# Key and value transfers issued from ScalarE's queue in a streaming encoder layer

**Profiler page.** One profiled execution on the slowest core, in us unless ns is written; L12 is line 12 of the kernel. 1 busy time (PEld: TensorE's weight loads), 2 busy tenths in 40 slices (PEclk: granted clock), 3 DMA queues, 4 the chain that ended last, 5 costly groups with the idle time before them and its releaser, 6 DMA issues.

```text
span 740.9 us, 7917 instructions; the slowest of 8 cores (726.5 to 740.9 us)
## 1 busy us (share of the span) xinstructions
PE 610.9 (82%) x2758; PEld 427.4 (58%) x2758; DVE 580.5 (78%) x572; ACT 403.8 (54%) x474; POOL 387.5 (52%) x223
## 2 busy tenths in 40 slices
PE   5146987888997979796979999999993999098995
PEld 4035766666765646474747776776642655055563
DVE  3999999996869785948497987887994687088883
ACT  4332222223777765857576564748670894166671
POOL 2254655763015454655465999999996000013364
PEclk9557989898999989898999999999996999699998
DMA  8993879797998886969687967768991896499991
GB/s 255 322 324 115 250 247 299 254 291 262 285 329 242 260 290 213 306 197 321 216 303 249 303 199 238 250 223 290 309 363 72 281 335 186 142 330 349 331 348 44
DMA packets 57486, 193.09 MB, mean 261 GB/s; under 512 B 10793, under 2 KB 11049, under 8 KB 56786
## 3 DMA queue, kind: packets, MB, share of 16 engines
q1 hardware_dynamic: 57446, 192.58, 79.8%
HBM read 191.22 MB, written 1.34 MB: 260 GB/s over the span
## 4 chain that ended last, share of the span: by engine, by line
POOL 25%; PE 22%; DVE 21%; issue 12%; DMA 9%; SPq 5%; ACT 4%; POOLq 0%; DVEq 0%; ACTq 0%
POOL acc L683 12%; POOL taps L677 10%; DVE ada_acc L899 9%; DMA w_raw<-in_w 9%; PE ps L1395 7%; DVE w_lo L886 5%; PE ps L1425 4%; SPq L597 3%; ACT w_hi L705 2%; PE ps L1312 2%; PE ps L1220 2%; PE ps L1412 2%; POOL mg L690 2%; PE ps L1201 2%; DVE sq L1057 2%
## 5 line engine op out<-in xcount | busy, mean ns | idle before, releaser
L886 DVE TENSOR_TENSOR w_lo<-w_raw,w_hi 128x1024 fp32r<-128x1024 f32 x226 | 316.5, 1439 | 82.7 <-ACT w_hi L705 82.3
L705 ACT ACTIVATE w_hi<-w_raw 128x1024 fp32r<-128x1024 f32 (+1 forms) x242 | 244.9, 1046 | 151.7 <-DMA w_raw<-in_w_kv 68.7
L666 POOL TENSOR_TENSOR gate_acc<-gate_acc,w_raw 128x1024 f32<-128x1024 f32 x30 | 92.9, 3105 | 120.6 <-ACT w_raw L714 120.5
L899 DVE SCALAR_TENSOR_TENSOR ada_acc<-w_raw,c_silu,ada_acc 128x512 f32<-128x512 f32 x112 | 124.2, 1169 | 1.0 <-DMA w_raw<-in_w 0.8
L1395 PE MATMUL ps<-w_hi,h_hi 128*74 128x512 f32 (+1 forms) x288 | 117.3, 407 | 1.9 <-DVE w_lo L886 1.8
L1395 PE MATMUL ps<-w_hi,h_lo 128*74 128x512 f32 (+1 forms) x288 | 113.7, 395 | 0.0
L1395 PE MATMUL ps<-w_lo,h_hi 128*74 128x512 f32 (+1 forms) x288 | 113.4, 394 | 0.0
L683 POOL TENSOR_TENSOR acc<-taps,acc 128x296 f32<-128x296 f32 x58 | 86.5, 1491 | 0.0
L677 POOL TENSOR_TENSOR taps<-ext,conv_w 128x296 f32<-128x296 f32 x62 | 73.7, 1190 | 4.7
L690 POOL TENSOR_TENSOR mg<-mg_a,mg_b 74x512 f32<-74x512 f32 x4 | 18.6, 4657 | 108.7 <-DVE mg_b L1142 108.7
L642 POOL TENSOR_TENSOR w_lo<-w_raw,w_hi 128x896 fp32r<-128x896 f32 x16 | 44.0, 2753 | 37.9 <-ACT w_hi L705 37.9
(11 more groups left out here) (194 smaller groups left out, 971.3 us busy)
## 6 DMA issues: line engine op xcount, KB each, us to landing
w_raw<-in_w SPq DMA_DIRECT2D x322, 512.0 KB, 7.7
w_raw<-in_w_kv SPq DMA_DIRECT2D x16, 448.0 KB, 10.0
past_v<-in_past_v SPq DMA_DIRECT2D x8, 576.0 KB, 9.4
x_t<-in_x SPq DMA_DIRECT2D x4, 1024.0 KB, 10.9
past_k<-in_past_k SPq DMA_DIRECT2D x8, 512.0 KB, 5.8
b_gate<-in_b_gate SPq DMA_DIRECT2D x1, 592.0 KB
x_own<-in_x_own SPq DMA_DIRECT2D x1, 592.0 KB
out_y<-y_out SPq DMA_DIRECT2D x4, 148.0 KB
```

The source lines that it names most:

```text
L666: pool.tensor_tensor(dst, dst, w_raw[:, WHERE["gate", k, half] % RING], ALU.add).then_inc(gate_step, 1)
L705: act.activation(w_hi[:, s % PARTS, 0:w], w_raw[:, n % RING, 0:w], ACT.Copy).then_inc(hi_ready, 1)
L886: dve.tensor_tensor(w_lo[:, n % RING, 0:w], w_raw[:, n % RING, 0:w], w_hi[:, s % PARTS, 0:w].bitcast(F32), ALU.subtract).then_inc(lo_ready, 1)
L899: ins = dve.scalar_tensor_tensor(out=dst, in0=w, scalar=c_silu[:, k:k + 1], in1=dst, op0=ALU.mult, op1=ALU.add)
```

**Starting point.**

| what | before |
|---|---|
| median of 3 runs | 742.54 us (739.26 to 755.5) |
| span of the profiled execution, slowest core (core 1) | 740.9 us |
| spans of the 8 cores in it | 726.5 to 740.9 us |
| median span, granted clock: cores 0 to 3; cores 4 to 7 | 737.0 us, 0.902; 731.7 us, 0.899 |
| busy over the span: TensorE, VectorE, ScalarE, GpSimd | 610.9, 580.5, 403.8, 387.5 us |
| from 225 to 525 us (attention): the same four | 273.5, 237.1, 197.7, 210.4 us |
| from 225 to 525 us: granted TensorE clock, DMA busy share, GB/s | 0.95, 0.79, 257 |
| past_k, past_v: issues, median us from issue to landing | 8 and 8, 5.8 and 9.4 us |

**Task.**

```python
h = _rmsnorm(x, norm_g) * (1 + scale[:, None]) + shift[:, None]
z = jnp.einsum('btd,de->bte', h, w_in)
q, k, v, f_logit, g_a, glu_in, g_b, m_a, m_b = jnp.split(z, _split_points(), axis=-1)
k = _rmsnorm(k.reshape(B, T, N_HEADS, HEAD_DIM), k_g)
...
k_all = jnp.concatenate([k_cache.astype(k_new.dtype), k_new], axis=1)
v_all = jnp.concatenate([v_cache.astype(v_new.dtype), v_new], axis=1)
...
s = jnp.einsum('bqhd,bkhd->bhqk', q, k_all, preferred_element_type=jnp.float32) * scale
bias = Fq[..., :, None] - F[..., None, :]
s = jnp.where(mask, s + bias, -jnp.inf)
p = jax.nn.softmax(s, axis=-1)
out = jnp.einsum('bhqk,bkhd->bqhd', p.astype(v_all.dtype), v_all)
```

**Modification.** The first head's cached keys and values stay on SyncE, as plain statements. The loads for heads 1 to 7 and the eight stores each of new keys and new values move, with their waits, into ScalarE's stages. The plan gives them the same piece numbers. On SyncE a stage of number n was done right after the load of piece n + 12; on ScalarE it is done ahead of the high halves of its step n.

```diff
-    stages = {"pe": {}, "act": {}, "dve": {}, "sp": {}}
+    stages = {"pe": {}, "act": {}, "dve": {}}
...
-        at("sp", n + 2, "store_k", t)
-        at("sp", max(kept.get((t, 1), first), n), "store_v", t)
+        at("act", n + 2, "store_k", t)
+        at("act", max(kept.get((t, 1), first), n), "store_v", t)
...
-        at("sp", b + 1, "past_k", t + 1)
+        at("act", b + 1, "past_k", t + 1)
...
-        at("sp", d + 1, "past_v", t + 1)
+        at("act", d + 1, "past_v", t + 1)
...
-            def stage(what, t):
-                if what == "past_k" and t < H:
-                    if t:
-                        sp.wait_ge(sc_done, t)
-                    sp.dma_start(past_k[:], a["past_k"][t]).then_inc(past_landed, 16)
...
                 if n == FIRST + PARTS:
-                    stage("past_k", 0)
-                    stage("past_v", 0)
+                    sp.dma_start(past_k[:], a["past_k"][0]).then_inc(past_landed, 16)
+                    sp.dma_start(past_v[:], a["past_v"][0]).then_inc(pastv_landed, 16)
...
                 load_piece(n)
-                for s in PLAN["sp"].get(n - RING, []):
-                    stage(*s)
...
             def stage(what, *arg):
+                if what == "past_k" and arg[0] < H:
+                    t, = arg
+                    act.wait_ge(sc_done, t)
+                    act.dma_start(past_k[:], a["past_k"][t]).then_inc(past_landed, 16)
+                if what == "past_v" and arg[0] < H:
+                    t, = arg
+                    act.wait_ge(av_done, t)
+                    act.dma_start(past_v[:], a["past_v"][t]).then_inc(pastv_landed, 16)
+                if what == "store_v":
+                    t, = arg
+                    if t < HEADS0:
+                        act.wait_ge(v0_kept, t + 1)
+                    else:
+                        act.wait_ge(kv_kept, 2 * (t - HEADS0 + 1))
+                    if t:
+                        act.wait_ge(v_stored, 16 * t)
+                    act.dma_start(o["v"][t], kv_raw[:, t % HEADS0, 1, OWN0:WIN]).then_inc(v_stored, 16)
+                if what == "store_k":
+                    t, = arg
+                    act.wait_ge(kn_ready, t + 1)
+                    if t:
+                        act.wait_ge(k_stored, 16 * t)
+                    act.dma_start(o["k"][t], kn[:, OWN0:WIN]).then_inc(k_stored, 16)
```

**Outcome.** The kernel now needs 0.63% more time.

The changed kernel took 747.75 us, median of 20 runs (742.51 to 760.49), against 743.25 us for the kernel before, also of 20 runs. The ratio is 1.0063 (95% interval 1.0037 to 1.0090), that is 4.7 us slower.

The account below looks back on a forecast made before the run. The prediction took TensorE to bound the kernel from 225 to 525 us. A gain of 2 to 4 us and a loss of 2 to 5 us summed to about +1 us on 740.9, so 742 us, range 732 to 754.

Parts of the forecast that it names:

- TensorE bounds the stretch from 225 to 525 us; its waits at the scores are what counts: From 225 to 525 us: TensorE busy 273.5 of 300 us, losing time mostly at scores, 16.7 us waiting for joined keys.
- Much of ScalarE's waiting falls where it would have waited anyway: ScalarE, 225 to 525 us: 57 us of added work and standing, against 102 us idle, mostly overlaps waits it already had.
- Eight prepared high halves keep TensorE fed: At ScalarE's in-order waits: eight high halves prepared ahead keep TensorE supplied while ScalarE stands.
- Fourteen waits for scores and values, 3.2 us each as VectorE's for the scores, at most 44 us: ScalarE's in-order waits for each head's scores and values: about 3.2 us each, fourteen coming to at most 44 us.
- A loss of 2 to 5 us: On ScalarE, 225 to 525 us: its added issues and waits cost 2 to 5 us through later high halves and key squares.
- ScalarE pays 13 us for issues: ScalarE takes over 30 issues at 0.43 us each, as one takes on SyncE, coming to 13 us.
- A gain of 2 to 4 us from SyncE's freed queue: Before 425 us, where TensorE has idle time to give back: taking 30 issues and two waits off SyncE gains 2 to 4 us.
- The two waits on SyncE: Waits at moved transfers on SyncE's queue that held weights behind them, 8.8 and 5.9 us; the change removes them.
- DMA work is unchanged: Across the moved key and value transfers: each moves as many bytes as before, so DMA work stays the same.
- 765 us, slower by over 2%, if ScalarE's waits come through in proportion: Rival: ScalarE close behind the weights; 42.3 of 102 of its 57 us reaches TensorE, 24 us; slower by over 2%, chance 0.12.

**Why the prediction was wrong.**

The prediction was 742 us, a gain of 2 to 4 us and a loss of 2 to 5 us that cancel within the scatter. The kernel got 4.7 us slower, 747.75 us. That lies within the range given, 732 to 754 us, but it is a loss clear of the runs' interval where none was forecast.

**The main cause.** ScalarE works in order, and its wait for a head's scores, taken over with the load of the next cached keys, was put ahead of the next head's key squares, a high half, a gate piece and a table load, which ScalarE used to do while TensorE computed those scores. ScalarE stood 41.8 us ahead of its key squares in the changed kernel. With the loads issued from the same queue but behind the exponential, the ratio to the kernel before was 0.9969 instead of 1.0063, so the place of the wait costs 7.0 us of 743. With no transfer moved and only the seven waits for scores added to ScalarE, the kernel was slower by 1.41%.

Point by point:

- *TensorE bounds the stretch from 225 to 525 us; its waits at the scores are what counts.* This step failed. TensorE was the busiest engine there, but the chain that ended last, on the page before, has 22% of the span in GpSimd's convolution (taps and acc), as much as in all of TensorE (PE):

```profile
POOL 25%; PE 22%; DVE 21%; issue 12%; DMA 9%; SPq 5%; ACT 4%; POOLq 0%; DVEq 0%; ACTq 0%
POOL acc L683 12%; POOL taps L677 10%; DVE ada_acc L899 9%; DMA w_raw<-in_w 9%; PE ps L1395 7%; DVE w_lo L886 5%; PE ps L1425 4%; SPq L597 3%; ACT w_hi L705 2%; PE ps L1312 2%; PE ps L1220 2%; PE ps L1412 2%; POOL mg L690 2%; PE ps L1201 2%; DVE sq L1057 2%
```

  The convolution starts when the last gate piece has been scaled by ScalarE and added by GpSimd, and TensorE's channel sum needs its end: TensorE stood 11.6 us there before and 13.5 us after, mean of the cores. The first tap of the convolution came 4.4 us later, the channel sum 4.6 us. With most of the convolution left out, the kernel before took 0.9807 of its time and the changed one 0.9840, so the change then cost 0.0033 and not 0.0063. The intervals of the two overlap: that the convolution carries the delay is likely for a part of it, and how large a part stays open.
- *Much of ScalarE's waiting falls where it would have waited anyway.* Half right. The wait for data at the exponential did go, from 16.8 to 0.4 us on core 4. But the time was spent ahead of some 4 us of work instead of behind it, so the exponential came 3.9 us later. Idle time can be exchanged for idle time only if nothing that is ready stands behind the new wait.
- *Eight prepared high halves keep TensorE fed.* It held for the matmuls: on core 4 TensorE waited 14.0 us for VectorE's joined keys before and after. It says nothing of the gate pieces, which GpSimd takes as soon as ScalarE has scaled them, with none in reserve: it waited 92.7 us for them from 220 to 525 us before, up to 10.7 us at a time, and 101.0 us, up to 15.1, after (core 4).
- *Fourteen waits for scores and values, 3.2 us each as VectorE's for the scores, at most 44 us.* Too small. On core 4 the seven waits for scores alone held ScalarE 49.1 us (41.8 ahead of the squares, 7.3 ahead of a high half), 7.0 us each. Part of that is the wait for the joined keys, whose store stands ahead of the load. ScalarE came to these places earlier than VectorE came to its own, while the scores had yet to begin.
- *A loss of 2 to 5 us.* The mechanism was among those named (later high halves and key squares), the size was not: 7.0 us by the two placements of the load, and 6.7 us (a ratio of 1.0090) from a single added wait at head 4's scores.
- *ScalarE pays 13 us for issues.* An issue took 0.35 us there. In the kernel with the loads behind the exponential, 17 of the 30 issues on core 4 lie wholly within an activation, as the last section shows for one, so most of the 13 us was no cost.
- *A gain of 2 to 4 us from SyncE's freed queue.* 0.31% or 2.3 us, by the kernel that has the move without the waits for the scores; its interval (0.9938 to 1.0001) just reaches no gain. The two waits on SyncE, 14.7 us in sum, were gone. Up to the channel sum that kernel was 3.7 us ahead on the mean of the cores (557.3 against 561.0 us), and lost some of it where SyncE issues the store of the forget logs, which took 22.4 us and not 20.0.
- *DMA work is unchanged.* It held: 193.09 MB in both, a busy share of 0.79 and 0.80 from 225 to 525 us. The Trainium skill's page "Trainium Kernel Development and Optimization", section Key Constraints, says that transfers from several issuing engines run on the same 16 DMA engines, so that spreading them only saves issue time. The trace agrees as far as it goes: total GB/s over the span was 261 before and 258 after.
- *765 us, slower by over 2%, if ScalarE's waits come through in proportion.* They didn't: the 41.8 us became 7.0 us at the end. That most of them were caught up between two heads is likely but was not measured.

The order is strict. On core 4 the keys to be squared were in place at 377.3 us, and a high half and a gate piece stood behind the squares; none of them started before 385.26 us, 0.45 us after the issue ahead of them began. The Trainium skill's page "TensorE: Matmul & The Clock Gate", section "Architectural detail", on engine queue depths, calls ScalarE's and VectorE's queues strict first-in, first-out; this stretch of the trace agrees with it.

What stays open is where the 2.3 us of the freed SyncE queue come from, how much of the delay goes by the convolution and how much by TensorE's own stream, how the loss divides among the seven waits, and why the waits without the moved transfers cost 1.41%, more than the change.

**What to carry to other kernels.**

When a transfer moves to an engine that computes, its wait moves too, and it blocks everything behind it in that engine's order: put it behind the first instruction that needs the same event anyway (here the exponential, which needs the scores), where it waits for nothing. Ask not only whether the busiest engine is fed, but what the in-order engine hands to the engine on the chain that ends last; here a single wait of 5.83 us ahead of the last two gate pieces, which stand ahead of GpSimd's 165 us of convolution, made the kernel before 0.9% slower. And a bare wait added to the kernel before is a cheap experiment that tells the wait from the transfer.

**What the runs showed of the hardware.**

An issue of a transfer and an activation can run at the same time on ScalarE. The kernel with the loads behind the exponential, ScalarE's timeline on core 4:

```profile
375.33 1.17 ACT L829 ACTIVATE probs<-ps,stat_neg 74x1088 f32<-74x1088 f32 x1 [1.12 <-DVE stat_neg L1073]
375.34 0.35 ACTq L736 DMA_DIRECT2D past_k<-in_past_k  x1
376.40 0.18 ACT L829 ACTIVATION_READ_ACCUMULATOR probs<-ps,stat_neg 74x1 f32 x1
376.49 2.00 ACT L680 ACTIVATE w_hi<-w_raw 128x1024 fp32r<-128x1024 f32 x2
```

The issue at 375.34 us lies wholly within the exponential of 1.17 us that stands ahead of it, and the next activation follows without a gap. All seven of these loads lie so on this core. So an issue with nothing to wait for cost ScalarE next to nothing here; what cost was the wait ahead of it.

The issue of a small store can hold a queue for long: the store of the forget logs held SyncE 19.3 to 20.9 us on the eight cores before, and TensorE stood 17.9 to 21.2 us for weights behind it.
